# The S5 input projection of a hybrid recurrent trunk, written straight into its by-residue layout with 32-column tiles

**Profiler page.** One profiled execution on the slowest core, in us unless ns is written; L12 is line 12 of the kernel. 1 busy time (PEld: TensorE's weight loads), 2 busy tenths in 40 slices (PEclk: granted clock), 3 DMA queues, 4 the chain that ended last, 5 costly groups with the idle time before them and its releaser, 6 DMA issues.

```text
span 896.0 us, 21934 instructions; the slowest of 8 cores (880.1 to 896.0 us)
## 1 busy us (share of the span) xinstructions
PE 797.5 (89%) x9588; PEld 612.9 (68%) x9588; DVE 478.9 (53%) x1098; ACT 247.9 (28%) x530; POOL 75.3 (8%) x217
## 2 busy tenths in 40 slices
PE   4698799989899689799989988997999797999996
PEld 3255566665455457665777567756998796999995
DVE  0448999954167854664675458466134235333335
ACT  3331102040232325401541046203411201322223
POOL 7004970000000000000000000000000000000000
PEclk9789788888779879899999999898999998899998
DMA  8951104032452550002000200002624399899900
GB/s 258 309 171 38 57 0 107 1 101 72 153 188 101 188 148 1 2 3 71 7 2 3 95 7 2 2 23 82 226 105 143 96 285 298 264 286 295 301 19 29
DMA packets 69551, 101.67 MB, mean 113 GB/s; under 512 B 2896, under 2 KB 41424, under 8 KB 69456
## 3 DMA queue, kind: packets, MB, share of 16 engines
q1 hardware_dynamic: 67008, 96.88, 33.8%
q10 hardware_dynamic: 2448, 3.39, 1.3%
HBM read 98.99 MB, written 1.27 MB: 112 GB/s over the span
## 4 chain that ended last, share of the span: by engine, by line
PE 71%; DVE 15%; DMA 7%; ACT 3%; issue 2%; SPq 1%; DVEq 0%; ACTq 0%
PE ps L658 69%; DMA W<-in_w_ada 7%; DVE arena L1843 3%; PE ps L662 2%; DVE arena L2250 1%; DVE mixer L1843 1%; DVE arena L1846 1%; DVE arena L2279 1%; DVE xo L1846 1%; DMA W<-in_w_in 1%; DVE Y L1843 1%; DVE Y L1846 1%; ACT arena L1442 1%; DVE Y L2096 1%; DVE hT L1843 1%
## 5 line engine op out<-in xcount | busy, mean ns | idle before, releaser
L658 PE MATMUL ps<-hT,W 128*128 128x134 f32 (+2 forms) x1520 | 361.7, 389 | 16.3 <-DVE Y L2096 11.6
L658 PEld LDWEIGHTS ps<-hT,W 128*128 128x128 f32 x1520 | 239.4, 201 | 89.4 <-DVE Y L2096 12.0
L658 PEld LDWEIGHTS ps<-arena 64*64 64x64 f32 (+3 forms) x6088 | 181.2, 137 | 93.8 <-issue 57.4
L658 PE MATMUL ps<-arena 64*64 64x64 f32 (+6 forms) x6088 | 217.7, 231 | 26.2 <-DVE arena L2361 5.9
L1442 ACT ACTIVATE arena<-ps 128x512 f32<-128x512 f32 (+9 forms) x188 | 85.4, 480 | 259.3 <-PE ps L658 247.4
L658 PE MATMUL ps<-hT,arena 128*128 128x134 f32 x896 | 108.0, 283 | 4.6 <-DVE hT L2401 4.6
L658 PEld LDWEIGHTS ps<-hT,arena 128*128 128x128 f32 x896 | 106.7, 195 | 5.2 <-issue 4.2
L1846 DVE SCALAR_TENSOR_TENSOR arena<-arena,PAR 128x134 f32<-128x134 f32 x88 | 31.5, 358 | 77.0 <-ACT arena L1810 74.6
L1843 DVE TENSOR_TENSOR arena<-arena 128x200 f32<-128x200 f32 (+13 forms) x84 | 43.2, 514 | 41.1 <-PE ps L658 37.7
L633 POOL COPY arena<-arena 128x4 f32<-128x4 f32 x22 | 4.1, 187 | 597.1 <-DMA arena<-in_conv_state 597.1
L2279 DVE COPY_PREDICATED arena<-mixer,ps 128x512 f32<-128x512 uint32 x32 | 23.5, 733 | 45.2 <-PE ps L658 44.6
(11 more groups left out here) (238 smaller groups left out, 666.3 us busy)
## 6 DMA issues: line engine op xcount, KB each, us to landing
W<-in_w_ada SPq DMA_DIRECT2D x12, 2048.0 KB, 10.2
W<-in_w_in SPq DMA_DIRECT2D x8, 2048.0 KB, 9.3
arena<-in_w_up SPq DMA_DIRECT2D x16, 1024.0 KB, 9.4
arena<-in_w_down SPq DMA_DIRECT2D x8, 1024.0 KB, 7.2
W<-in_w_in SPq DMA_DIRECT2D x13, 512.0 KB, 7.7
W<-in_w_up SPq DMA_DIRECT2D x6, 1024.0 KB, 9.6
arena<-in_w_out SPq DMA_DIRECT2D x2, 2048.0 KB, 12.9
W<-in_w_down SPq DMA_DIRECT2D x3, 1024.0 KB, 6.8
```

The source lines that it names most:

```text
L658: return nc.tensor.matmul(out, lhsT, rhs, start=start, stop=stop, skip_group_check=True)
```

**Timings so far.**

| | us |
|---|---|
| time before, median of 3 runs (lowest to highest) | 903.78 (899.24 to 906.78) |
| the profiled execution's own time | 897.85 |
| its span on the slowest core, core 1 | 896.0 |
| PE (matmul) busy | 797.5 (89%) |
| PEld (weight load) busy | 612.9 (68%) |
| VectorE busy | 478.9 (53%) |
| ScalarE busy | 247.9 (28%) |
| chain that ended last, share of PE / VectorE / DMA | 71% / 15% / 7% |
| spans of the eight cores | 880.1 to 896.0 |
| mean granted TensorE clock of the eight cores | 0.909 to 0.943 |

**Task.**

```python
h = modulate(h_res, p['g_mix'], sh1, sc1)          # RMSNorm, scale, shift: (tokens, 1024)
z = h @ p['w_in']
u_a, p_b, q_c, f_c, i_c, og_c, gate_logits = jnp.split(z, IN_SPLITS, axis=-1)
y_a, s5_new = s5_mixer(u_a, ...)                   # u_a: 256 columns
y_b, shift_new, rw_new = rwkv7_mixer(p_b, ...)
y_c, hg_new = hgrn2_mixer(q_c, f_c, i_c, og_c, ...)
# s5_mixer, per group of 16 channels and 64 complex states:
#   e_t = B u_t;  s_t = a s_(t-1) + e_t;  y_t = Re(C s_t) + d u_t; then gelu and a gated linear map
```

**Change tried.** The S5 chunk is projected as 8 blocks of 32 channels. For a block, four matmuls with the same 32 weight columns and with every fourth token of `hT` as moving side (258 of them) write the four groups of 32 partitions of one bank. The first six blocks are summed together over the tiles of `hT` as they arrive, the last two follow. ScalarE copies each bank straight to `U4`; `U5` and the 16 VectorE copies are gone. The sample tokens of `hT` are modulated ahead of the VectorE share of the prompt tokens and no longer behind it. Waits and bank numbers are renumbered to match, and the load of the S5 gate weights waits for an earlier point of VectorE's work.

```diff
--- before.py
+++ after.py
@@ -88,7 +88,7 @@
 def mixer_chunks():
 
     out = [("ada", c, 1) for c in range(4)]
-    out += [("s5", 0, 2 * G), ("hg", 0, 2 + 2 * G), ("hg", 1, 2 * G + 2), ("rkv", 0, 0)]
+    out += [("s5", 0, NJ), ("hg", 0, 2 + 2 * G), ("hg", 1, 2 * G + 2), ("rkv", 0, 0)]
     out += [("ada", c, 1) for c in range(4, 12)]
     out += [("rkv", j, 0) for j in range(1, 4)]
     out += [("gate", c, GATE_TILES) for c in range(3 * KT // GATE_TILES)]
@@ -191,7 +191,6 @@
         Yw = Yf[:, 0:KT * WN].rearrange("p (k t) -> p k t", k=KT)
 
 
-        U5 = carve(0, 2, T)
         FIR = carve(0, NJ, DS, 32)
         wglu = carve(1024, 2, SW)
         ZH = carve(2112, 4, 2, T)
@@ -486,7 +485,7 @@
             weights(index[("hg", 0)])
             weights(index[("hg", 1)])
 
-            sp.wait_ge(sem("s5_set"), 4)
+            sp.wait_ge(sem("s5_set"), 2)
             sp.dma_start(wglu, I["s5_w_glu"].rearrange("(k p) c -> p k c", p=P)).then_inc(sem("s5_in"), 16)
             weights(index[("rkv", 0)])
 
@@ -752,22 +751,24 @@
             i = index[("s5", 0)]
             arrived(i)
             w = wslot(i, 0, 8, 256)
-            take(0, 1)
+            def by_residue(k, j, first, last):
+
+                for p_ in range(DS):
+                    m = mm(pb[j % 6][32 * p_:32 * p_ + 32, 0:M], w[:, k, 32 * j:32 * j + 32], hT[:, k, DS - 1 - p_::DS], first, last)
+                if last:
+                    m.then_inc(sem("gemm_done"), 1)
+                    give("u4_ev", j % 6)
+
+            take(*range(6))
             for n, k in enumerate((4, 0, 5, 1, 6, 2, 7, 3)):
                 pe.wait_ge(*((sem("hp_ready"), k + 1) if k < HK0 else (sem("h_ready"), k - HK0 + 1)))
-                for g in range(2):
-                    m = mm(pb[g][:, 0:GW], w[:, k, 0:P], hT[:, k, gcol(g)], n == 0, n == 7)
-                    if n == 7:
-                        m.then_inc(sem("gemm_done"), 1)
-                        give("z_ev", g)
-            pe.wait_ge(sem("h_ready"), 5)
-            take(2)
-            for k in range(8):
-                m = mm(pb[2][:, 0:GW], w[:, k, 0:P], hT[:, k, gcol(2)], k == 0, k == 7)
-            m.then_inc(sem("gemm_done"), 1)
-            give("z_ev", 2)
-            ring[0] = G
-            gemm(w, P, 8, h, "z_ev")
+                for j in range(6):
+                    by_residue(k, j, n == 0, n == 7)
+            for j in range(6, NJ):
+                take(j % 6)
+                for k in range(KT):
+                    by_residue(k, j, k == 0, k == KT - 1)
+            ring[0] = NJ
 
             def hg_tiles(c, *tiles):
                 i = index[("hg", c)]
@@ -817,7 +818,7 @@
                 m.then_inc(sem("bc_turned"), 1)
                 give("bc_ev", b)
             pe.wait_ge(sem("bc_ev"), 4)
-            pe.wait_ge(sem("s5_set"), 4)
+            pe.wait_ge(sem("u4_ev"), NJ)
             for j in range(NJ):
                 for ri in range(2):
                     b = misc_bank()
@@ -856,7 +857,7 @@
                 give("tok_ev", b, b + 1, b + 2)
 
             def values_turned(t):
-                pe.wait_ge(sem("z_ev"), 6 * G + 2)
+                pe.wait_ge(sem("z_ev"), 4 * G + 2)
                 to_tokens(ZH[:, 2, t, :], 0)
 
             def keys_turned(t):
@@ -1538,8 +1539,10 @@
             base = signals[index[("s5", 0)]]
             act.wait_ge(sem("h_ready"), 5)
             act.wait_ge(sem("x_kept"), 1)
-            for t in range(2):
-                z_evac(compact(U5[:, t, :]), ACT.Copy, base + G * t)
+            for j in range(NJ):
+                act.wait_ge(sem("gemm_done"), base + j + 1)
+                copy(U4[:, j, :], pb[j % 6][:, 0:M]).then_inc(sem("u4_ev"), 1)
+            ring[0] = NJ
             def window(dst):
                 def go(g, bank, fn):
                     yield nc.scalar.activation(dst[:, OC], bank[:, 0:NO], fn)
@@ -1875,10 +1878,10 @@
             step(tt(MOD[:, 0:16], pb[0][:, 0:16 * NSEQ].rearrange("p (a b) -> p a b", b=NSEQ), b_ada, ADD), "mod_ready")
 
             scales(0)
+            shifted(0)
             for k in range(HK0, KT):
                 x = hT[:, k, 0:TP]
                 step(v.tensor_scalar(x, x, GSC[:, 0, k, 0:1], MOD[:, k, 0:1], MUL, ADD), "h_ready")
-            shifted(0)
             dve.wait_ge(sem("hp_ready"), HK0)
             step(v.memset(flag[:], 0.0), "h_ready")
             V = lambda k: s5v[:, k, :]
@@ -1995,17 +1998,12 @@
                 step(v.tensor_scalar(C0[hp, 1, :, cols], CT[hp, 1], -1.0, None, MUL))
             step(v.memset(flag[:], 1.0), "s5_set")
 
-            dve.wait_ge(sem("z_ev"), 2 * G)
-            for p_ in range(DS):
-                for q in range(4):
-                    step(v.tensor_copy(U4[32 * p_:32 * p_ + 32, q::4, :], U5[32 * q:32 * q + 32, :, DS - 1 - p_::DS]))
-            step(v.memset(flag[:], 1.0), "s5_set")
             step(tt(I32, idS[:, 0:32], idS[:, 32:64], ADD))
             step(tt(dI[:], I32.unsqueeze(1).to_broadcast([P, NJ, 32]), par("s5_dd", 0, NJ).unsqueeze(2).to_broadcast([P, NJ, 32]), MUL))
             step(v.memset(flat3(FIR), 0.0))
             for a in range(2):
                 dve.wait_ge(sem("bc_turned"), a + 5)
-                kern = pb[(4 * G + 2 + a) % 6].rearrange("p (j l c) -> p j l c", j=4, l=DS)
+                kern = pb[(NJ + 2 * G + 2 + a) % 6].rearrange("p (j l c) -> p j l c", j=4, l=DS)
                 js = slice(4 * a, 4 * a + 4)
                 for p_ in range(DS):
                     qp, o = slice(32 * p_, 32 * p_ + 32), DS - 1 - p_
@@ -2176,7 +2174,7 @@
                     pick(m_lt[:, l, :], 0 if l % 2 == 0 else 3, l < 2)
 
                     if t == 0 and l == 2:
-                        dve.wait_ge(sem("z_ev"), 6 * G + 4 + G)
+                        dve.wait_ge(sem("z_ev"), 5 * G + 4)
                         mix(Zk, 12, TMP, flat(Lx))
                         told("lora_mixed")
                     elif t == 1 and l in first_pair:
@@ -2201,7 +2199,7 @@
 
             def scaled(t):
 
-                dve.wait_ge(sem("z_ev"), 6 * G + 4)
+                dve.wait_ge(sem("z_ev"), 4 * G + 4)
                 dve.wait_ge(sem("hn_done"), t + 1)
                 step(v.tensor_scalar(Hn[:, 0:WN], pb[3][:, 0:WN], 1.0 / 64, RMS_EPS, MUL, ADD), "hn_ev")
                 root(2 + t)
@@ -2213,7 +2211,7 @@
             dve.wait_ge(sem("y5_done"), NJ)
             step(v.memset(att[:], 0.0))
             step(v.memset(Zr, 0.0))
-            dve.wait_ge(sem("z_ev"), 4 * G + 2)
+            dve.wait_ge(sem("z_ev"), 2 * G + 2)
             for t in range(2):
                 if t == 0:
                     gated(0)
```

**Outcome.** Slower: a run takes 1.1% more time than it did.

The changed kernel takes 912.61 us (median of 14 runs, 905.83 to 957.18) against 903.11 us (14 runs, 897.65 to 958.83) for the kernel before: 1.0111 times as long, 95% interval 1.0081 to 1.0142. It is slower, by some 10 us. The profiled execution has a span of 910.5 us on its slowest core, core 6. The ratios here leave out runs in which one half of the chip was held at a lower clock; in the last pair of experiments cores 4 to 7 had the lower clock in nearly every run, the kernel before included, so that pair is compared on cores 0 to 3. The first four experiments ran on one chip and the last pair on another, each with the kernel before beside it.

What follows compares the result with a forecast made beforehand. TensorE was taken to bound the kernel, with slack right behind the S5 projection. +4.5 us of projection, -4.5 us hidden in the wait and -1 us for copies meant no change beyond the spread: 904 us, range 896 to 926.

Steps and rivals of the forecast that it cites:

- the sum: Whole kernel: +4.5 us of projection, -4.5 us hidden in the wait, -1 us for copies, so no change beyond the spread.
- the likeliest case: Whole kernel: a time within 1% of the kernel before, chance 0.57.
- slower by over 1%: Whole kernel: a time more than 1% above the kernel before, chance 0.30.
- the columns streamed stay equal: S5 projection: 48 x 344 columns before, 64 x 258 after, if four 32-column tiles run abreast; 40 us against 35.5 us.
- The other side: S5 projection: if four strided streams run at half rate, the stage grows by about 30 us more, only some 5 hidden.
- The price of that side, 927 us: Whole kernel: the time predicted if the four strided streams of the S5 projection run at half rate.
- The 8.9 us wait swallows it: First transposes: PE's 8.9 us wait for VectorE's S5 coefficients hides the 4.5 us longer projection.
- The two VectorE operations moved ahead of the first tile: Ahead of the first h tile: two small VectorE operations vanish in the same 8.9 us wait, costing nothing.
- A gain of about 1 us: At 120 to 140 us: removing 16 VectorE copies, 16.1 us, gains at most PE's 0.95 us of idle time there.

Runs made afterwards that it cites:

- the last pair of experiments: Neighbouring tokens plus 44 extra matmuls, and the changed kernel as it is: 918.6 and 918.3 us on cores 0 to 3, against 901.9 us before.
- The first four experiments: Changed kernel with neighbouring tokens 905.71 us, one strided 128-column stream 928.91 us, every second token 906.09 us; kernel before with 14 extra matmuls 911.28 us.

**Why the prediction was right or wrong.**

The main cause of the measured outcome is the strided read of `hT` as moving side. TensorE takes every fourth float, one in each 16 bytes, at about half its rate: the S5 projection's 512 records need 59.0 us, and with nothing changed but neighbouring tokens in their place (which gives the S5 branch its tokens in the wrong order) 32.1 us, at a lower clock; at equal clock that is 2.1 times. With that edit alone the kernel took 905.71 us against 909.38 us for the kernel before on the same chip (0.9938 times, interval 0.9886 to 0.9989), while as changed it is 1.0111 times as long (1.0081 to 1.0142) as the kernel before in the first comparison. The two intervals lie apart, and a kernel with the strided read and whole 128-column tiles, on the chip of the 905.71 us, took 928.91 us: the strided read accounts for the whole loss and hides a small gain.

- The forecast was 904 us with a range of 896 to 926 us; 912.61 us lies in the range, but the sum, no change beyond the spread, did not come out: the slowdown is 0.8 to 1.4%. Whether it is the likeliest case (within 1%, 0.57) or slower by over 1% (0.30) that came, the interval leaves open. That the number came so near is luck. The sum had the projection 4.5 us longer and measured was 29.7 us, and most of the difference never reached the end, in part by a higher clock that the prediction did not have.
- **The failed step: "the columns streamed stay equal", hence 0.31 us a set of four and 40 us in all.** The estimate was fitted to two groups of narrow tiles, of 96 and of 512 columns, whose moving sides are neighbouring elements. For such reads it was, if anything, too high: with neighbouring tokens a set took 0.25 us, at a clock of 0.88 to 0.96, and the projection with the HGRN2 tile behind it 32.47 us against 31.32 us before, 1.2 us more where 4.5 us were counted. The read that the change makes costs 0.46 us a set. Equal columns were no measure of equal time, since the access pattern was not that of the rows used.
- **The other side, named in the prediction, was the right mechanism**: "if four strided streams run at half rate, the stage grows by about 30 us more". These 30 us come on top of the 4.5 us, some 34 us in all; the stage grew by 29.7 us and its end moved by 31.8 us. Four streams were no condition for it: with 128-column tiles and a single strided stream the 128 records took 58.7 us. Reading every second token cost little (33.0 us against 32.1 us with neighbouring ones). Other strides and other types than float32 were not run.
- **The price of that side, 927 us, was too high.** That price let some 25 us through to the end. The wait behind the projection, 8.9 us, swallowed that much, and the transposes started 22.7 us later. Of these, only 10 us arrive in the measured time.

  Core by core, in one profiled execution of each kernel, the account is uneven. Core 2 had a clock of 0.99 at 97 to 120 us and 0.87 at 120 to 140 us before, and 1.00 after: its transposes come 22.7 us later, the second half of its S5 output 18.2 us later, its end 24.8 us later. Core 1 had 0.84 and 0.81 at 97 to 140 us before and 1.00 after: 22.9 us, then 17.7 us, and at its end 6.2 us. In the mean the spans of cores 0, 1, 6 and 7, which stood at 0.81 before, grew by 8.1 us, those of cores 2 to 5 by 17.0 us; core 1 was the slowest before. In the ten runs of the changed kernel that the ratio uses, the two groups average the same, 900.7 and 901.2 us.

  Why the clock stayed lower on four cores before is not shown. Filling the 8.9 us pause of the kernel before with matmuls changed nothing (1.0018 times the kernel before on the same chip). Delaying the transposes as much by ordinary matmuls, with neighbouring tokens, cost on cores 0 to 3 of another chip as much as the strided read (918.6 and 918.3 us against 901.9 us for the kernel before). So some 16 us is what such a delay costs there. That it was 10 us in the first comparison goes with the higher clock after (0.936 to 0.956 against 0.909 to 0.943); that link is argued from the traces and not shown, and the cause of that clock stays open.
- **"The 8.9 us wait swallows it" was right as a mechanism**: the wait went from 8.9 us to nothing, and came back (4.1 to 7.3 us) when the tokens were neighbouring. It was sized against 4.5 us and met 31.8 us. The two VectorE operations moved ahead of the first tile were rightly counted as nothing: PE's wait before the projection grew from 1.56 to 2.08 us.
- **"A gain of about 1 us" from the copies was too small as read.** It was bounded by the 0.95 us of idle time on core 1, whose clock was 0.81 there. On cores 2 to 5, at higher clock, PE reached the same point earlier and waited 4.9 to 5.2 us in the kernel before, against 2.1 to 3.1 us with neighbouring tokens and no copies. The two profiles are of separate comparisons. The whole change but for its strided read brought 3.7 us between medians (0.1 to 1.1%); how that divides among copies, order and waits was not measured.
- **VectorE's relief did not reach the path**, as argued: 25.3 us less busy time (478.9 to 453.6 us), and waits of 20.1 and 17.5 us for PE where there were 0.6 and 6.7 us. More than the 16.1 us of copies is gone: VectorE's sums of 64 partitions by 512 behind the transposes took up to 2.54 us each before, beside busy GpSimd, and 0.68 us after, where they come when GpSimd is done. That GpSimd is the reason is not shown.
- A new wait appears: 7.66 us for VectorE's scans ahead of the second half of the S5 output, on the slowest core, where it was 0.61 us before. It is no cost of the change by itself: cores 2 to 5 of the kernel before, at a higher clock than the other four, had it too (7.66 and 7.67 us). PE reached that point earlier on them and waited for what it had gained.

The Trainium skill, "SBUF — State Buffer", the section "Door 1: The DMA port swizzle", has SBUF in lines of 16 bytes, where full rate needs at least two accesses to a line. The runs agree: with two floats of each 16 bytes the projection took 33.0 us, against 32.1 us for neighbouring ones, and with one float of each 16 bytes 59.0 us. The same passage also says that for float32 a stride of 4 is free. Here it is not: 59.0 against 32.1 us for 512 records. The measurement decides.

**What to carry to other kernels.**

Before a layout change is moved into a matmul's moving side, look at the bytes between neighbouring columns: at 8 bytes float32 streamed nearly at full rate (33.0 against 32.1 us), at 16 bytes at about half (59.0 us). Price a matmul from rows with the same access pattern and not only the same column count. Busy time saved on another engine (25.3 us here) counts only where TensorE waits for that engine, and how long it waits is to be read on a core at high clock as well as on the slowest one.

**What the runs showed of the hardware that was not expected.**

- One strided stream through the full array (58.7 us) is as slow as four through 32-column tiles (59.0 us) for the same columns, so the cost goes with how each stream reads and not with how many there are.
- Four 32-column tiles with their own weights, loaded four times over, ran abreast at 0.25 us a set of 258 columns. The 512 weight loads of 120 ns each were hidden: 32.47 us for the projection and the HGRN2 tile behind it, against 31.32 us in the kernel before, which has 96 loads for the projection in place of 512, streams the same columns and ran at a higher clock (1.00 against 0.96 at 60 to 87 us).
- The strided stage took the same time on every core, 59.0 to 59.1 us in the changed kernel and 58.6 to 58.7 us with 128-column tiles. The stage with neighbouring tokens followed the clock: 30.4 us at a mean of 0.92, 33.6 us at 0.83.
- The granted clock at 87 to 120 us, with PE busy nearly all the way on strided reads at half rate, was 1.00 on all eight cores in each of the three profiles that had the strided stage. In the stage with neighbouring tokens it was 0.88 to 0.96 at 60 to 87 us. The Trainium skill, "TensorE: Matmul & The Clock Gate", the section "Seeing it yourself", names a peak-current limit that takes a whole die to 13/16 of full clock. The level agrees with the 0.81 seen here in the kernel before, but there it stood on cores 0, 1, 6 and 7 and not on cores 2 to 5 at the same time, which is not by die.
